# Where the tiles of modulation weights stand in a transformer trunk's stream of weights

**Trace summary.** One profiled execution on the slowest core, in us unless ns is written; L12 is line 12 of the kernel. 1 busy time (PEld: TensorE's weight loads), 2 busy tenths in 40 slices (PEclk: granted clock), 3 DMA queues, 4 the chain that ended last, 5 costly groups with the idle time before them and its releaser, 6 DMA issues. The chain is left out here.

```text
span 3110.9 us, 42263 instructions
## 1 busy us (share of the span) xinstructions
PE 2867.5 (92%) x13740; PEld 2177.8 (70%) x13740; DVE 2032.6 (65%) x2885; ACT 1584.7 (51%) x2482; POOL 648.4 (21%) x563
## 2 busy tenths in 40 slices
PE   5999998899899999999779999989997999999994
PEld 4677776677677777777556777756775777777774
DVE  4544445565588888888835444465545888888886
ACT  2342423442357777777533334244323677777772
POOL 1000000000034553333110000000001456433330
PEclk9999999999899999999889999999998999999997
DMA  7123342233569999999612243313334899999985
GB/s 227 63 88 139 104 135 89 71 123 130 204 223 362 356 366 368 359 368 357 265 63 73 96 134 114 135 62 101 115 122 175 332 358 355 361 373 361 361 325 220
DMA packets 124556, 671.47 MB, mean 216 GB/s; under 512 B 27628, under 2 KB 29036, under 8 KB 90444
## 3 DMA queue, kind: packets, MB, share of 16 engines
q1 hardware_dynamic: 91040, 605.91, 52.4%
q0 software_dynamic: 31424, 57.44, 5.5%
q10 hardware_dynamic: 1932, 6.16, 0.9%
HBM read 656.60 MB, written 55.28 MB: 229 GB/s over the span
## 5 line engine op out<-in xcount | busy, mean ns | idle before, releaser
L2135 DVE TENSOR_TENSOR ew_lo<-ew,e_hi 128x2048 fp32r<-128x2048 f32 x258 | 591.9, 2294 | 184.1 <-ACT e_hi L1934 181.7
L707 PE MATMUL bank<-h_hi,w_hi 128*128 128x512 f32 x1248 | 516.4, 414 | 57.7 <-DVE w_lo L641 24.4
L1934 ACT ACTIVATE e_hi<-ew 128x2048 fp32r<-128x2048 f32 x260 | 497.4, 1914 | 79.1 <-PE bank L2341 79.1
L641 DVE TENSOR_TENSOR w_lo<-raw,w_hi 128x1024 fp32r<-128x1024 f32 x198 | 242.5, 1225 | 426.4 <-ACT w_hi L633 425.8
L707 PE MATMUL bank<-h_hi,w_lo 128*128 128x512 f32 x1248 | 505.7, 405 | 0.0
L707 PE MATMUL bank<-h_lo,w_hi 128*128 128x512 f32 x1248 | 504.1, 404 | 0.0
L2341 PE MATMUL bank<-e_hi,x_hi 128*128 128x512 f32 x1040 | 418.2, 402 | 0.1
L2341 PE MATMUL bank<-ew_lo,x_hi 128*128 128x512 f32 x1040 | 407.5, 392 | 0.0
L2341 PE MATMUL bank<-e_hi,x_lo 128*128 128x512 f32 x1040 | 405.4, 390 | 0.0
L633 ACT ACTIVATE w_hi<-raw 128x1024 fp32r<-128x1024 f32 x198 | 208.3, 1052 | 278.9 <-DMA raw<-in_wmix 161.9
L707 PEld LDWEIGHTS bank<-h_hi,w_hi 128*128 128x128 f32 x1248 | 241.7, 194 | 145.4 <-issue 53.1
(11 more groups left out here) (317 smaller groups left out, 4400.6 us busy)
## 6 DMA issues: line engine op xcount, KB each, us to landing
ew<-in_wexp SPq DMA_DIRECT2D x130, 2048.0 KB
raw<-in_wmix SPq DMA_DIRECT2D x297, 512.0 KB, 4.0
ew<-in_wexp SPq DMA_DIRECT2D x130, 1024.0 KB
ew<-y_d SPq DMA_DIRECT2D x8, 2048.0 KB, 14.5
ew<-y_d SPq DMA_DIRECT2D x8, 1024.0 KB, 7.7
ada0a<-in_ada SPq DMA_DIRECT2D x2, 2048.0 KB, 13.5
ada0b<-in_ada SPq DMA_DIRECT2D x2, 2048.0 KB, 22.2
h_d<-htok ACTq DMA_DIRECT2D x8, 512.0 KB, 12.7
```

Of the source, the lines that this page charges most:

```text
L641: nc.vector.tensor_tensor(w_lo[q % SPLIT][:], raw[u % RAW][:], w_hi[q % SPLIT][:].bitcast(F32), ALU.subtract).then_inc(lo_done, 1)
L707: ins = nc.tensor.matmul(out, lhs, rhs, start=start, stop=stop)
L1934: nc.scalar.activation(e_hi[h][:], up_part(ew, j, h), ACT.Copy).then_inc(whi_done, 1)
L2135: nc.vector.tensor_tensor(up_part(ew_lo, j, h), up_part(ew, j, h), e_hi[h][:].bitcast(F32), ALU.subtract).then_inc(wlo_done, 1)
```

**Old kernel.**

| | before |
|---|---|
| median of three runs | 3112.56 us |
| the profiled execution's own time | 3112.57 us |
| its span in the trace | 3110.9 us |
| TensorE (PE) busy | 2867.5 us, 92% |
| VectorE (DVE) busy | 2032.6 us, 65% |
| ScalarE (ACT) busy | 1584.7 us, 51% |
| granted TensorE clock, mean | 0.968 |

**Computes.**

```python
c_act = jax.nn.silu(c)
for l in range(DEPTH):
    mod = c_act @ ada_w[l] + ada_b[l]
    sh1, sc1, g1, sh2, sc2, g2 = [m[:, None, :] for m in jnp.split(mod, 6, axis=-1)]
    h = rmsnorm(x, norm_mix_g[l]) * (1.0 + sc1) + sh1
    proj = h @ w_in[l]
    ...
    branch = jnp.einsum('bsnw,nwd->bsnd', ys, w_branch[l])
    gate = jax.nn.sigmoid(gates.reshape(b, s, N_BRANCH, d))
    merged = jnp.sum(gate * branch, axis=2)
    x = x + g1 * (merged @ w_out[l])
    h = rmsnorm(x, norm_ffn_g[l]) * (1.0 + sc2) + sh2
    ...
    x = x + g2 * y.reshape(b, s, d)
```

**Modification.** The 48 modulation tiles are hung on other jobs. `place_ada` spreads them evenly over the jobs with products of the phases that it is given. It was given seven phases with 87 such jobs; it is given the four that run beside the attention, with 42 such jobs, so that every job has one and every seventh has two. The tiles' order among themselves, their number and the arithmetic stay.

```diff
-    place_ada([j[phase] for phase in ("projB", "gbA", "projC", "gbB", "projD", "gbC", "gbD")])
+    place_ada([j[phase] for phase in ("projB", "projC", "projD", "gbC")])
```

**Estimate beforehand.** TensorE was taken to limit the lone gate stages and to be busy throughout attention D. Attention losing 61 us a layer against 20 won gave 41 net, 82 for both layers, hedged to 3180 us, range 3120 to 3230.

**After the run.** The kernel now needs 4.0% more time.

The kernel became slower: 3237.93 us (3230.84 to 3239.23, four runs) against 3111.44 us for the kernel before in the same comparison. The ratio is 1.0398, with a 95% interval of 1.0383 to 1.0414, so some 126 us more. The profiled execution took 3239.22 us with a span of 3237.6 us.

A forecast was written before the change was run, and what follows sets the result against it.

The forecast's parts named there:

- TensorE was the limit in the gate stages and lost 22.3 us a layer there: Gate stages running alone: TensorE idles 5.5, 8.2 and 8.6 us; three raw buffers for their own tiles win back 20.
- The cost is the order of the loads: Attention: the next weight tile's buffer comes free only once the modulation tile before it is reduced, and its split is wanted next.
- 12 waits of 5.24 us: Attention D: nearly all 12 splits wait 5.24 us, 63 us; with 55 of work and 9 times 1.28, 130 us.
- The window of 90 us: Attention D before the change, taken as 90 us long, with TensorE busy 90.0 us and VectorE working 55.10 us.
- Part of it overlaps other waits: Attention stages: some blocked time falls together with other waits, leaving +30 us in D, 61 us a layer over all four.
- a hedge from 3194 (3112 plus 82) to 3180 us: Whole kernel: the forecast time was moved a little towards more overlap, to 3180 us.

**Why the prediction was wrong.**

**What made the kernel slower.** Weight tiles (each split for TensorE by ScalarE and VectorE) and modulation tiles (each reduced by VectorE to one column) pass through the same three load buffers. A modulation tile holds its buffer until VectorE has reduced it, and the reduction stood at the end of the job (a group of products with one output) that the tile was hung on. After the change nearly every weight tile beside the attention has a modulation tile ahead of it. The next weight tile's load can then start only after that reduction, and its split is the next thing in VectorE's and ScalarE's lists, ahead of steps of the attention. Each time both engines stand idle for a load: in one round of the trace the reduction ends at 659.48 us, the load is issued at 659.66, and VectorE starts the split at 664.38, after 4.89 us of idle time. In the attention of branch D (layer 0) VectorE's idle time before the splits went from 23.1 to 65.7 us, and the stage from 101.4 to 142.9 us. With the reductions moved from the end to the start of the same jobs, nothing else changed, the kernel took 3111.24 us in place of 3237.93. Of the 93.9 us that the attention stages of layer 0 had lost, 67.5 came back; the other 26.4 stay and are covered by what the gate stages win.

**What the prediction said, step by step.**

- *TensorE was the limit in the gate stages and lost 22.3 us a layer there, of which 20 would return.* The direction was right. The three stages became 7.6, 12.5 and 6.8 us shorter, 26.9 us in all. Of that, 17.7 us are idle time of TensorE that went; the other 9.2 us are busy time for the same products (214.8 us before, 205.6 after), as the granted clock rose from 0.98, 0.96 and 0.98 to 1.00. The prediction had no term for the second part.
- *The cost is the order of the loads, not the 1.28 us of a reduction.* Right for the larger part. With 64 of 1024 columns in each reduction VectorE worked less in the attention of D than before the change (50.13 against 59.07 us), and the kernel still took 3157.6 us, 1.5% more than before. But that is 80 us less than with whole reductions, so their length counts too once they stand in the chain.
- *In D 12 waits of 5.24 us make 130 us of work and waits in a stage of 90, 40 too many.* The waits are right (65.7 us against 63), though 5.24 us was a single case and the longest of its stage before the change. That the stage then grew by 41.5 us is partly luck. The window of 90 us cut the stage short: it is 101.4 us long, VectorE works 59 us in it, and the same sum gives 59 + 63 + 12 = 134 us, 32 more than the stage had. The sum put VectorE's other waits at nothing, and 11.1 us of them were still there.
- *Part of it overlaps other waits, so +30 us for D, +15 for B, +6 for A, +10 for C: 61 us.* This is the step that failed. Measured are +41.5, +18.5, +12.1 and +21.8: 93.9 us. The last move, a hedge from 3194 (3112 plus 82) to 3180 us, went the wrong way too, and the top of the range, 3230, lay below 3237.93.

**Where the overlap was and where not.** VectorE's time in a stage is its work, its idle time before splits and its other waits. What each gained or lost by the change, in layer 0:

| attention | idle before splits | work | other waits | stage | forecast |
|---|---|---|---|---|---|
| A | +23.7 | +5.9 | -17.5 | +12.1 | +6 |
| B | +37.0 | +7.7 | -26.2 | +18.5 | +15 |
| C | +13.8 | +5.1 | +2.9 | +21.8 | +10 |
| D | +42.6 | +7.0 | -8.1 | +41.5 | +30 |

The other waits are what can absorb a new one. In A and B there was a large one: VectorE waited for TensorE's products with the values before it copied the next probabilities. In D it was small. These waits (total us, times, longest) in A, B and D, before the change:

```profile
DVE pt L1065 <- PE bank L1089: 24.1, 12, 5.3
...
DVE pt L1065 <- PE bank L1089: 29.0, 9, 5.3
...
DVE pt L1065 <- PE bank L1089: 7.6, 5, 2.7
```

After it:

```profile
DVE pt L1065 <- PE bank L1089: 8.0, 4, 3.3
...
DVE pt L1065 <- PE bank L1089: 6.0, 4, 2.3
...
DVE pt L1065 <- PE bank L1089: 1.7, 2, 1.2
```

In C nothing was absorbed: TensorE was already waiting for VectorE, and that wait itself grew. Waits of TensorE in the attention of C, first before the change, then after it (L1052 turns the probabilities, L1175 turns a set of outputs):

```profile
PE bank L1052 <- DVE pr L1038: 11.7, 10, 2.8
PE bank L1175 <- DVE on L1156: 5.3, 4, 4.3
```

```profile
PE bank L1052 <- DVE pr L1038: 23.5, 6, 7.6
PE bank L1175 <- DVE on L1156: 9.2, 4, 4.3
```

The two waits grew by 11.8 and 3.9 us in a stage that grew by 21.8 us. No sum had been made for this stage; +10 was a guess. VectorE's new idle time and work there, 18.9 us, would have been close.

**The clock fell as well.** In the attention of C the mean granted clock fell from 0.96 to 0.82, and in that of D from 0.97 to 0.87, and TensorE's busy time for the same products in D rose from 100.09 to 116.50 us. Counted on TensorE, the four stages grew by 56.8 us of idle time and 37.1 us of busy time, and the prediction had no term for the second. The two ways of counting can't be added. In D VectorE waited directly for TensorE only 6.0 us after the change (13.7 before), which speaks for slower products that mostly ran beside VectorE's chain and didn't lengthen it. No run held the clock, so how much of the 126 us it makes stays open. With the reductions at the start of their jobs the clock in D came back part of the way, to 0.92.

**What to carry to other kernels.**

Before work is moved to a stage with free engine time, look at the ring of buffers that its data pass through. If the moved item holds a buffer until it is used, and the next item's use follows directly behind it in the same list, a load stands in series with the engine: VectorE's idle time before a split was 1.7 to 8.5 us beside the attention after the change, for 1.28 us of moved work. Consume such an item as early as it is there. How long the load queue waits for buffers doesn't show the trouble: in the attention of D that was 90% of the stage before, 89% in the slow kernel and 99% with the reductions at the start of their jobs. Look at how long the engine that wants the tile waits for its load (7.5, 61.6 and 19.9 us). And to judge whether a new wait is absorbed, look at the waits that the engine already has in that stage. Here the attention stages A, B, C and D had 34.4, 37.8, 24.3 and 19.2 us of them, and 17.5, 26.2, none and 8.1 us were absorbed, so even their sum is too hopeful.

**What the runs showed of the hardware that was not expected.**

A stretch in which TensorE is busy nearly all the time can still have a low granted clock. In one slice of 15 us of the attention of D after the change TensorE was busy 13.81 us at a mean granted clock of 0.79 (start:end, length, then busy us of PE, PEld, DVE, ACT and POOL, the granted clock, the DMA share and GB/s).

```profile
650.00:665.00 15.00, 13.81 (x74) 9.30 (x74) 9.26 (x23) 4.45 (x15) 0.00 (x0) 0.79 0.29 105
```

A mean of 0.79 is a mixture of the full level, 2.4 GHz, and the lower one, 1.2 GHz. The slice ahead of it, 635 to 650 us, had only 9.34 us of TensorE busy time at 0.98, and VectorE stood idle for the last 7.95 us before 650.04. So busy TensorE time in a stage with waits is partly slow time, and must not be read as work.
